# A recurrence handled by single feature tiles instead of pairs of tiles, in an eight-core encoder layer

## The edit

The recurrence goes by 16 single tiles, each with one convolution, one gate slab, one decay and one scan. Feature slabs of the recurrence are named `f` (512 KB, one tile and eight of the 16 input blocks, two per tile); those of the keys stay `u`. Features are computed two tiles ahead of their gates, with two PSUM banks in turn. Tiles 0 and 1 and the first half of tile 2 are computed in the attention part, whose filler starts later (the first three `g_mla` slabs no longer stand among the keys' slabs). `nope` and `rope` use the other pair of PSUM banks. Sine, cosine and softplus work is done earlier. Places in SBUF are granted from a longer list (`mid`, `side`, `high`, `key` are new), and the first input tile is loaded by itself, ahead of the first slab.

```diff
-    fill = one("g_mla", 3, KD) + do("g_mla_out") + one("g_lru", 0, KD) + do("g_lru_out") + one("m_mla", 0, 4) + do("g_lru_turn") + one("m_mla", 4, KD) + do("m_mla_out")
+    fill = one("g_mla", 0, KD) + do("g_mla_out") + one("g_lru", 0, KD) + do("g_lru_out") + one("m_mla", 0, KD) + do("m_mla_out")
     fill += one("o_mla", 0, KD) + do("o_mla_out") + one("m_lru", 0, KD) + do("m_lru_out")
...
-    order += one("g_mla", 0, 1) + u(8, 3) + do("kv_out", 0) + do("q_turn") + one("g_mla", 1, 2) + do("q_sum") + one("g_mla", 2, 3) + u(9, 3) + do("kv_out", 1)
...
-    for p in range(PAIRS):
-        if p:
-            order += u(p, 0)
-        n = (2, 2, 2, 1) if p < 2 else (2, 2, 1, 0)
-        order += (do("xc", p - 1) if p else []) + more(n[0]) + (one("o_lru", 2 * p - 4, 2 * p - 2) if p > 1 else []) + u(p, 1) + more(n[1])
-        order += (do("gate", p - 1, 0) + do("sig", p - 1, 0) if p else []) + u(p, 2)
-        order += (do("gate", p - 1, 1) + do("sig", p - 1, 1) if p else []) + more(n[2]) + (do("decay", p - 1) if p else []) + u(p, 3)
-        order += (do("scan", p - 1) if p else []) + do("conv", p) + more(n[3])
-    p = PAIRS - 1
-    order += more(2) + one("o_lru", 2 * p - 2, 2 * p) + do("xc", p) + do("gate", p, 0) + do("sig", p, 0) + more(1) + do("gate", p, 1) + do("sig", p, 1) + do("decay", p)
-    order += more(KD) + do("scan", p) + one("o_lru", 2 * p, 2 * p + 2) + do("merge") + one("ple", 0, KP) + do("merge_turn") + do("ple_out")
+    order += u(0, 3) + do("kv_out", 0) + do("q_turn") + u(1, 3) + do("kv_out", 1) + do("q_sum") + do("kr") + do("kv_sum")
+    order += one("nope", 0, 2) + do("kv_spread") + do("kr_turn") + one("nope", 2, 4) + do("nope_out") + more(2) + do("nope_turn") + do("kv_turn") + more(1)
+    order += one("rope", 0, 2) + do("rope_out") + do("wk", 0, 0) + do("wk", 0, 1) + more(2) + do("qa_turn", 0) + do("rope_turn") + f(0, 0)
+    order += do("scores", 0) + more(3) + do("p_turn", 0) + more(3) + do("latent", 0) + more(3) + do("wv", 0, 0) + do("wv", 0, 1) + more(2)
+    order += do("wk", 1, 0) + do("gated", 0) + f(0, 1) + do("o_turn", 0) + more(1) + do("wk", 1, 1) + more(1) + do("qa_turn", 1) + more(1)
+    order += do("scores", 1) + more(2) + f(1, 0) + do("p_turn", 1) + more(3) + do("latent", 1) + do("scale", 0) + do("conv", 0) + more(3)
+    order += do("wv", 1, 0) + do("wv", 1, 1) + do("gated", 1) + do("xc", 0) + more(1) + f(1, 1) + do("o_turn", 1) + more(4) + f(2, 0) + do("g_lru_turn")
+
+    for c in range(KD - 4):
+        order += (f(c + 2, 0) if c else []) + do("gate", c) + do("sig", c) + do("scale", c + 1) + more(2) + do("decay", c) + do("conv", c + 1)
+        order += f(c + 2, 1) + do("scan", c) + do("xc", c + 1) + more(1) + (one("o_lru", c - 1, c) if c else [])
+
+    c = KD - 4
+    order += f(c + 2, 0) + do("gate", c) + do("sig", c) + do("scale", c + 1) + more(1) + do("decay", c) + do("conv", c + 1)
+    order += f(c + 2, 1) + do("scan", c) + do("xc", c + 1) + more(1) + one("o_lru", c - 1, c)
+    order += do("gate", c + 1) + do("sig", c + 1) + do("scale", c + 2) + more(1) + do("decay", c + 1) + do("conv", c + 2)
+    order += f(c + 3, 0) + do("scan", c + 1) + do("xc", c + 2) + more(1) + one("o_lru", c, c + 1)
+    order += do("gate", c + 2) + do("sig", c + 2) + more(1) + do("decay", c + 2) + f(c + 3, 1) + do("scan", c + 2)
+    order += do("scale", c + 3) + do("conv", c + 3) + do("xc", c + 3) + more(3) + one("o_lru", c + 1, c + 2)
+    order += do("gate", c + 3) + do("sig", c + 3) + one("o_lru", c + 2, c + 3) + do("decay", c + 3) + do("scan", c + 3) + more(KD)
+    order += one("o_lru", c + 3, c + 4) + do("merge") + one("ple", 0, KP) + do("merge_turn") + do("ple_out")
...
+    grant(AT_RING, 2 * RING_PLACES, -1)
+    grant(AT_KV + 2 * G, 6, at[("q", 0, 1)], following(("kv_turn", 0, 0)))
+    grant(AT_SGT, 2, at[("f", 1, 1)], following(("g_lru_turn", 0, 0)))
+    grant(AT_KV, 10, at[("wv", 1, 1)])
+    grant(AT_SG, 2, at[("gate", 0, 0)])
+    grant(AT_HI, 4, at[("gate", KD - 1, 0)])
+    grant(0, KD // 2, at[("f", KD - 1, 0)])
+    grant(KD // 2 * G, KD // 2, at[("f", KD - 1, 1)])
+    grant(AT_KR, 1, at[("wv", 1, 1)])
+    grant(AT_QR + G, 1, at[("wv", 1, 1)])
...
-        split_due.setdefault(slabs[max(split_slabs[n - AHEAD], s - AHEAD_SLABS)], []).append(n)
+        due = max(due, split_slabs[n - AHEAD], s - (7 if s > recurrence else 3))
+        split_due.setdefault(slabs[due], []).append(n)
...
+            sp.dma_start(xraw[:, 0], xt[:, 0]).then_inc(x_first, 16)
...
+            def scale(c):
+                dve.wait_ge(slab_used, used("f", c, 1))
+                dve.tensor_tensor(ud[:], ps[:, F_BANK[c]], rs[:], ALU.mult).then_inc(u_scaled, 1)
...
                 if what == "x_spread":
+                    act.activation(spt[:, 1], spt[:, 0], ACT.Exp, scale=-1.0).then_inc(sp_exp, 1)
+                    act.activation(sin[:], tab[:, 0], ACT.Sin).then_inc(sin_ready, 1)
+                    act.activation(cos[:], tab[:, 0], ACT.Sin, scale=0.5).then_inc(sin_ready, 1)
...
                 if what == "q_out":
-                    act.activation(sin[:], tab[:, 0], ACT.Sin).then_inc(sin_ready, 1)
-                    act.activation(cos[:], tab[:, 0], ACT.Sin, scale=0.5).then_inc(sin_ready, 1)
...
                 if what == "g_mla_out":
...
-                    softplus()
...
+                elif what == "f":
+                    if j == 0 and i >= 4:
+                        pe.wait_ge(u_scaled, i - 1)
+                    for k in range(8 * j, 8 * j + 8):
+                        ins = features(s, F_BANK[i], (k - 8 * j) * P, 1, k, KD, h2[:, k, 0], h2[:, k, 1])
```

More of the change, by code:

```diff
@@ L60 @@
 LANDED = 24
-HI_PLACES, GATE_PLACES, RING_PLACES, AHEAD, AHEAD_SLABS = 4, 4, 5, 3, 5
+HI_PLACES, GATE_PLACES, RING_PLACES, AHEAD = 4, 2, 5, 3
 AT_HI = 2 * KD * S
 AT_GATE = AT_HI + HI_PLACES * G
-AT_GATE_HI = AT_GATE + GATE_PLACES * 2 * P
-AT_OWN = AT_GATE_HI + GATE_PLACES * 2 * P
+AT_KR = AT_GATE + G
+AT_OWN = AT_KR + G
 AT_RING = AT_OWN + G
@@ L82, in u, with f @@
         return [("u", p, j)]
+    def f(c, j):
+        return [("f", c, j)]
     def one(what, first, last):
@@ L107, in stream_order @@
[L107 to L112, removed]
@@ L122, in stream_order @@
[L122 to L124 removed]
+    order = u(0, 0) + u(1, 0) + u(0, 1) + u(1, 1) + one("q", 0, 1) + u(0, 2) + do("x_sum") + one("q", 1, 2) + u(1, 2) + do("x_spread") + one("q", 2, 4) + do("q_out")
+    order += u(0, 3) + do("kv_out", 0) + do("q_turn") + u(1, 3) + do("kv_out", 1) + do("q_sum") + do("kr") + do("kv_sum")
@@ L132, in stream_order, with places_of, following, grant @@
     return order
[L135 to L142, removed]
+def places_of(slabs, at, order):
+    def following(mark):
+        return next(at[key] for key in order[order.index(mark):] if key in at)
+    big, small = {}, {n: at[("wk", 1, 1)] for n in range(GATE_PLACES)}
+    def grant(start, places, since, until=len(slabs)):
+        for n in range(places):
+            big[len(big)] = [start + n * G, since, until]
+    grant(AT_RING, 2 * RING_PLACES, -1)
[8 more added lines that the diff above has]
+    grant(AT_QR + G, 1, at[("wv", 1, 1)])
+    assert len(big) % 2 == 0
     starts, before = [], []
@@ L145, in places_of @@
         if what == "gate":
[L146 to L150, removed]
-            size = WIDTH[what] // G
[L152 to L163, removed]
+            n = min(small, key=small.get)
+            start, used, small[n] = AT_GATE + n * 2 * P, small[n], s
+        else:
+            size = WIDTH[what] // G
+            n = min((n for n in big if n % size == 0 and s < big[n][2] and big[n + size - 1][0] == big[n][0] + (size - 1) * G), key=lambda n: max(big[n + m][1] for m in range(size)))
+            start, used = big[n][0], max(big[n + m][1] for m in range(size))
+            for m in range(size):
+                big[n + m][1] = s
+        assert used < s
         starts.append(start)
@@ L186, in trunk_layer @@
     at = {key: s for s, key in enumerate(slabs)}
-    early_slabs = {at[key] for key in order[order.index(("u", 9, 2)):order.index(("kv_turn", 0, 0))] if key in at}
-    starts, free_after = places_of(slabs, at, early_slabs)
-    first_early = min(s for s in early_slabs if AT_KV <= starts[s] < AT_KV + 8 * G)
+    starts, free_after = places_of(slabs, at, order)
+    first_early = min(s for s in range(len(slabs)) if AT_KV <= starts[s] < AT_KV + 8 * G)
+    recurrence = at[("f", 2, 0)]
     split_slabs = [s for s, key in enumerate(slabs) if key[0] in SPLIT]
     split_no = {slabs[s]: n for n, s in enumerate(split_slabs)}
-    split_due = {}
+    split_due, due = {}, 0
     for n, s in enumerate(split_slabs[AHEAD:], AHEAD):
-        split_due.setdefault(slabs[max(split_slabs[n - AHEAD], s - AHEAD_SLABS)], []).append(n)
-    u_slabs = [s for s in split_slabs if slabs[s][0] == "u"]
+        due = max(due, split_slabs[n - AHEAD], s - (7 if s > recurrence else 3))
+        split_due.setdefault(slabs[due], []).append(n)
```

(175 more changed lines are left out.)

112 lines of the change are left out of this document (44 added, 68 removed).

## What the kernel has to compute

```python
z = rms_norm(x, attn_norm) @ w_in                    # 512 x 2048 @ 2048 x 11328
q_lat, kv_lat, k_rope_raw, g_mla, u_lru, g_lru, m_mla, m_lru = split(z)
y_mla = (attention(q_lat, kv_lat, k_rope_raw) * silu(g_mla)) @ w_o_mla
# the recurrence, 2048 features = 16 blocks of 128, over all 512 tokens
xc = causal_dwconv(u_lru, conv_w, conv_b)            # 4 taps
r = sigmoid(xc @ w_rg + b_rg); i = sigmoid(xc @ w_ig + b_ig)      # 128 x 128 blocks
log_a = -8 * r * softplus(-lam); a = exp(log_a)
b = sqrt(-expm1(2 * log_a)) * i * xc
h[t] = a[t] * h[t - 1] + b[t]
y_lru = (h * silu(g_lru)) @ w_o_lru
merged = sigmoid(m_mla) * y_mla + sigmoid(m_lru) * y_lru
x = x + merged @ w_out
x = x + (p @ w_ple) * sigmoid(rms_norm(x, ple_norm) @ w_ple_gate)
out = rms_norm(x, final_norm)
```

## The kernel as it stood

| | |
|---|---|
| time, median of 3 runs | 691.67 us (691.2 to 693.55) |
| the profiled execution, its own time | 693.17 us |
| span of its slowest core (3) | 691.4 us |
| TensorE busy, 2828 matmuls | 618.2 us (89%) |
| VectorE busy | 260.7 us (38%) |
| ScalarE busy | 232.6 us (34%) |
| DMA, mean over the span | 185.78 MB, 269 GB/s |
| mean granted TensorE clock, core 3 | 0.955 of full speed |

### Profiler output for the unedited kernel

How to read it: one execution, slowest core, us unless ns; L and a number is a source line. 1 busy time by engine, 2 the same in 40 slices (tenths; PEclk the granted TensorE clock), 3 DMA queues, 4 the chain that set the end, 5 groups by cost and what they waited for, 6 DMA issues and landing times.

```text
span 691.4 us, 6877 instructions; the slowest of 8 cores (675.7 to 691.4 us)
## 1 busy us (share of the span) xinstructions
PE 618.2 (89%) x2828; PEld 365.3 (53%) x2828; DVE 260.7 (38%) x402; ACT 232.6 (34%) x302; POOL 1.4 (0%) x7
## 2 busy tenths in 40 slices
PE   2998699889797998999999999999999998449994
PEld 2876365346542666466656657475656564214332
DVE  4570714523302221125181553628281635340112
ACT  4550411334002121212551635454552536520011
POOL 0000000000000000000000000000000000000000
PEclk9999798999899999899999999999999999769998
DMA  8939853995559776999859395775757799979991
GB/s 244 297 128 308 309 174 118 320 343 230 220 191 327 273 273 217 316 335 348 312 199 379 131 355 206 264 299 199 256 198 289 257 323 343 375 267 327 357 395 46
DMA packets 32239, 185.78 MB, mean 269 GB/s; under 512 B 3856, under 2 KB 6288, under 8 KB 13264
## 3 DMA queue, kind: packets, MB, share of 16 engines
q1 hardware_dynamic: 31824, 184.16, 76.6%
q10 hardware_dynamic: 384, 1.18, 0.5%
HBM read 184.80 MB, written 0.52 MB: 268 GB/s over the span
## 4 chain that ended last, share of the span: by engine, by line
PE 69%; DMA 12%; DVE 10%; ACT 5%; SPq 2%; issue 1%; DVEq 0%; ACTq 0%
PE ps L945 67%; DMA raw_ring<-in_slab_u 7%; DVE xc L631 3%; DMA raw_ring<-in_slab_g_mla 2%; DMA raw_ring<-in_slab_g_lru 2%; SPq L333 1%; DMA raw_ring<-in_slab_wk 1%; DVE lo_ring L598 1%; PE ps L952 1%; SPq L326 1%; DVE ii L658 1%; ACT xc L401 1%; DVE ud L624 1%; ACT sqx L392 0%; ACT whi L374 0%
## 5 line engine op out<-in xcount | busy, mean ns | idle before, releaser
L945 PE MATMUL ps<-h,whi 128*128 128x512 f32 x640 | 202.7, 398 | 16.0 <-DVE lo_ring L598 14.4
L945 PEld LDWEIGHTS ps<-h,whi 128*128 128x128 f32 x640 | 119.6, 190 | 58.7 <-DVE lo_ring L598 17.0
L945 PE MATMUL ps<-raw_ring,hown 128*64 128x512 f32 (+1 forms) x424 | 102.7, 625 | 7.1 <-DMA raw_ring<-in_slab_g_mla 3.9
L945 PE MATMUL ps<-h,lo_ring 128*128 128x512 f32 x192 | 75.5, 393 | 0.0
L945 PEld LDWEIGHTS ps<-raw_ring,hown 128*64 128x64 f32 x424 | 29.8, 146 | 63.6 <-issue 50.0
L945 PE MATMUL ps<-h,lo_late 128*128 128x512 f32 x128 | 49.8, 389 | 0.0
L641 DVE TENSOR_TENSOR ii<-ii,xc 128x512 f32<-128x512 f32 x16 | 11.1, 692 | 100.4 <-ACT ii L414 100.4
L598 DVE TENSOR_TENSOR lo_ring<-raw_ring,whi 128x1024 fp32r<-128x1024 f32 x24 | 29.3, 1223 | 50.1 <-ACT whi L374 49.5
L413 ACT ACTIVATE rr<-ps,vec 128x512 f32<-128x512 f32 x16 | 11.0, 688 | 93.1 <-PE ps L945 93.1
L374 ACT ACTIVATE whi<-raw_ring 128x1024 fp32r<-128x1024 f32 x24 | 25.2, 1050 | 50.6 <-DMA raw_ring<-in_slab_u 50.6
L945 PEld LDWEIGHTS ps<-h,lo_ring 128*128 128x128 f32 x192 | 36.6, 191 | 8.0
(11 more groups left out here) (235 smaller groups left out, 757.2 us busy)
## 6 DMA issues: line engine op xcount, KB each, us to landing
raw_ring<-in_slab_g_lru SPq DMA_DIRECT2D x16, 1024.0 KB, 11.9
raw_ring<-in_slab_g_mla SPq DMA_DIRECT2D x15, 1024.0 KB, 12.9
raw_ring<-in_slab_u SPq DMA_DIRECT2D x24, 512.0 KB, 8.8
raw_ring<-in_slab_m_mla SPq DMA_DIRECT2D x10, 1024.0 KB, 11.5
raw_ring<-in_slab_o_mla SPq DMA_DIRECT2D x9, 1024.0 KB, 7.5
raw_late<-in_slab_u SPq DMA_DIRECT2D x16, 512.0 KB, 9.7
raw_late<-in_slab_o_lru SPq DMA_DIRECT2D x8, 1024.0 KB, 9.1
raw_ring<-in_slab_m_lru SPq DMA_DIRECT2D x8, 1024.0 KB, 7.4
```

Of the source, the lines that this page charges most:

```text
L945: return pe.matmul(o, l, r, start=start, stop=stop, skip_group_check=True)
```

## A guess before measuring

It took TensorE to bound the kernel, so gains could come only from its 73.2 us of idle time and its clock. Terms: -15 - 3 - 6 - 4 - 5 + 4 = -29 us, giving 662 us, range 646 to 682.

## On the chip

Run time went up by 1.7%.

The changed kernel is slower: 703.92 us (702.06 to 705.1) against 691.2 us (691.0 to 693.55), medians of five runs each, a ratio of 1.0169 with a 95% interval of 1.0154 to 1.0183.

What follows compares the result with a forecast made beforehand.

Steps and rivals of the forecast that it cites:

- 15 of the 20.5 us: End of the recurrence: TensorE's waits for the scans (15.3 us) and the convolution's low part (5.2 us) shrink by 15 us.
- the loads limit the end too: Near the end: DMA already at 99 to 100% for 43 us, so the last slabs can't come earlier by the whole gain.
- 10 us of single waits: Attention part: the 6.2 us before the queries' sum and the 3.7 us behind softplus go away, summed as -6 and -4.
- 5 us of waits for loads: Attention part: feature slabs spread the loads, so about 5 us less waiting for DMA.
- 4 us of new waits: Near the end, with little filler between two gates, and in the re-ordered early part: 4 us of new waits.
- the first wait: Start of the kernel: the wait of 12.8 us stays, as slab and tile arrive in the same time.
- the clock to stay up without the long wait: Stretch with the longest wait, where the clock fell to 0.67: without the wait it stays up, some 3 us gained.
- the table loads and fixed costs of single tiles: ScalarE and VectorE: each tile pays its own, mostly hidden, as both were busy only 122.4 and 131.7 of 294.0 us.
- The way to the slower side: Recurrence: a tile's chain doesn't fit between two gates, 2.5 us wait in each of 16 tiles, near 700 us; slower 0.07.

## Looking back

### Why the prediction was wrong

It forecast 662 us (646 to 682), 29 us faster, with 0.07 for slower; measured were 703.9 against 691.2 us.

The main cause of the outcome is that the loads set the end of the changed kernel. It leaves 39.7 MB to be loaded behind the last feature slab where the old one left 33.5 MB; the DMA engines are full there at 321 to 349 GB/s, and that stretch grew from 112.3 to 126.7 us. In it 20.5 us of waits for the last scans and convolution went and 23.9 us of waits for loads came, while TensorE's own work grew by 9.7 us (82.1 to 91.8 us busy), mostly by what had been moved there. With only half of each `out` slab loaded, 8.4 MB less, and the same matmuls the changed kernel took 21 us less (688.4 us against 709.4 us in its one run on that chip), while the kernel before gained nothing from the same cut (697.8 us in its one run against 693.05 to 696.56 us). Moving five 1 MB slabs of filler back into the middle of the recurrence gave 7.8 us (701.6 us, against the same one run).

Step by step:

- It expected that single tiles and six slabs beside the last chain bring back 15 of the 20.5 us that TensorE waits there. The waits went as forecast, but the time didn't follow: TensorE's waits for the last scans and for the last convolution, 15.3 and 5.2 us, vanished altogether. But while TensorE had waited, the DMA engines had been working at 344 to 386 GB/s, so the idle time had loaded the weights of the next stage. Without it TensorE came to those weights too early and waited 23.9 us for them. The prediction named this bound ("the loads limit the end too") and had the DMA share of 99 to 100% before it, yet gave it no term in the sum. This is the step that failed. It also counted the slabs kept back as pure cover: eight `m_lru` slabs instead of three stand behind the last features, against one `o_lru` slab fewer. At about 3 us of loading for each MB but 1.9 us of TensorE they lengthen a stretch that the loads fill.
- It expected 10 us of single waits and 5 us of waits for loads to go away in the early part, and 4 us of new waits there and near the end. The wait behind sine and cosine (6.2 us) and that behind softplus (3.7 us) are gone, as forecast; a wait of 3.5 us at the end of the attention part, which it hadn't counted, is gone too; the waits for loads of this part fell by 3.0 us only, from 10.7 to 7.7. The new waits were mis-sized, some 20 us instead of 4: 4.8 us for the gate's product `z` (ScalarE had a feature slab's split ahead of it, and that slab landed late), 3.0 us for `ud` in the first tile, 2.7 us for `wkz`, 2.6 us for the rotated queries, 1.4 us for `kvraw`, and 9.3 instead of 3.2 us for low parts besides the first wait. Half of these 9.3 us stand at one place: the timeline of the kernel after shows TensorE without work for 4.8 us up to 43.46 us, with the split of a keys' slab behind the squares of the whole input. The new rule puts this slab's split three slabs ahead of its use, where the old one had it four ahead, and it thereby comes behind the squares instead of ahead of them in the queues of ScalarE and VectorE:

```profile
40.39 1.99 ACT L389 ACTIVATE whi<-raw_ring 128x1024 fp32r<-128x1024 f32 x2
40.51 0.69 DVE L728 TENSOR_TENSOR sqx<-sqx 128x512 f32<-128x512 f32 x1 [0.34 <-ACT sqx L407]
41.24 0.69 DVE L730 TENSOR_TENSOR fold<-fold,sqx 128x512 f32<-128x512 f32 x1
42.18 2.36 DVE L605 TENSOR_TENSOR lo_ring<-raw_ring,whi 128x1024 fp32r<-128x1024 f32 x2 [0.24 <-DVE fold L730]
...
43.46 1.22 PE L949 MATMUL ps<-h,whi 128*128 128x512 f32 x2 [4.78 <-DVE lo_ring L605]
```

  TensorE's idle time ahead of the last feature slab's end rose from 579.12 - 536.03 = 43.1 to 576.59 - 529.54 = 47.1 us, where some 11 us less were forecast. The point was reached 2.5 us earlier only because work had been moved behind it, mainly four slabs (6.5 us of TensorE's busy time in all).
- It expected the clock to stay up without the long wait, for 3 us. It did: behind the last feature slab the granted clock was 0.95 instead of 0.89. But the loads paced that stretch, and it grew all the same.
- It expected the table loads and fixed costs of single tiles to stay mostly hidden, and the first wait to stay. Both held: ScalarE's busy time grew by 39.8 us, and from 350 to 500 us TensorE was busy 150.0 of 150 us; the first wait was 12.3 instead of 12.8 us. The way to the slower side that the prediction had named, a tile's chain that doesn't fit between two gates and costs 2.5 us in each of 16 tiles until it ends near 700 us, came in a small part: 3.0 us in the first tile and 1.4 to 1.5 us at each of the last three gates. That the time came out near its 700 us is the work of the loads.

What is left over is 6.2 us: with the five slabs moved the kernel is still 0.9% over the one before (on the other chip, where only cores 0 to 3 are compared, it was 2.7 us under it). Its trace shows both the new waits of the early part and 16.4 us of waits for `ple_gate`, with 34.8 MB behind the last feature slab. How much of the 6.2 us each has wasn't measured apart.

Also left open is why 2 MB more are outstanding than the four slabs explain. It isn't that the inputs' places (`h2`) are freed later, in halves at 562.4 and 576.6 us instead of in quarters from 546 us on: from 540 to 560 us the changed kernel loaded at 275 GB/s, hardly less than the 282 GB/s of the kernel before, and behind that both ran full. The shortfall stands ahead of it: from 500 to 540 us it loaded at 191 instead of 247 GB/s, 2.2 MB less, while its places were full. How much of this follows from the moved slabs isn't shown.

### What to carry to other kernels

Before covering an idle stretch of the busiest engine, look at what the loads do in it. If the DMA engines are full there, the idle time isn't free to take: list for the stage behind the last compute-heavy slab how many MB are still to come, divide by the rate of the full stretches, and put this beside the engine's own time. Work that is light on loads should be kept for the stretch with many loads, and load-heavy filler spent where the DMA engines have slack (here at 190 GB/s between 500 and 540 us), even if some of the last dependent chain then lies bare: here that gave 7.8 us, though a wait of 7.4 us for the scan came back.

### What the runs showed of the hardware

Short waits for loads left TensorE's clock up: with gaps of 0.5 to 1.6 us before nearly every slab the granted clock was 1.00 (2.4 GHz) from 640 to 680 us in the changed kernel. From 620 to 640 us, with gaps of 0.2 to 2.0 us, it was 0.91. The one gap of 13.1 us in the kernel before stood in a stretch with a mean of 0.67, between the two levels of 1.2 and 2.4 GHz, in which TensorE was busy 6.9 of 20 us; the eight matmuls right behind the gap took 3.68 us, where eight of the same form took 1.94 us at 584.88 us.
